# First pair of a round gathered by one-hot products between its expert products; fetched rows turned expert by expert

## The chip, the cores and the metric

One Trainium2 chip, one of its NeuronCores. The metric is the device time of one execution in microseconds (us), from a hardware measurement; less is better. PE is the matrix engine (TensorE), PEld its weight loads, DVE the vector engine, ACT the scalar engine, POOL GpSimd and SP the engine that issues most DMAs.

## What is computed

One step of a two-layer decoder on 264 tokens (256 of a prompt, 8 samples), D = 1024. What matters here is the last block of layer 1, a mixture of experts in float32:

```python
logits = (h @ w_router)
top_v, top_i = lax.top_k(logits, 2)              # 2 of 8 experts for each token
gates = softmax(top_v)
for e in range(8):
    out = out + combine[..., e:e+1] * ((silu(h @ w_gate[e]) * (h @ w_up[e])) @ w_down[e])   # 1024 -> 1408 -> 1024
```

`h` is the RMS-normed input; the weights of the eight experts are 138 MB, all read once from memory. Then the residual add and a final RMSNorm.

## The kernel before, in words

The dense layers come first (to about 633 us of the trace), then routing, then the experts. The experts are sorted by load, and each **pair** takes a large one (expert 0 of the pair, up to 96 tokens) and a small one (expert 1, up to 64); four pairs make a **round**, and with these inputs the round loop runs once. The loop over rounds is a hardware loop, the four pairs p are unrolled in it.

A pair's weights are 24 **chunks**, u = 0 to 23 (`moe_phase`): u 0 to 3 gate and 4 to 7 up of the large expert, 8 to 15 the same of the small one, 16 to 19 down of the large, 20 to 23 down of the small. A gate or up chunk is 1408 KB, a down chunk 1536 KB, the last of four 1024 KB. They pass through 8 slots in SBUF (`raw` and `wide`, four each). SP issues the load of chunk u + 8 once PE has used chunk u (`moe_used`, `slot_free`), so at most eight loads are outstanding; the DMA queue serves them in turn. PE waits for the landing (`moe_full`) before each chunk (`moe_chunk`, products on L2226, 48 PE instructions for a gate or up chunk of the large expert).

Tokens reach the experts in `xg`, features on partitions, tokens as columns. There are two ways to fill it:

- **One-hot products.** `oh` holds, for each token, a one-hot row over the slots of the experts. `ht` is h by token (split in two parts), `hts` the samples. Five products of 128 stationary columns give one feature group of 128 for one expert (L2138, L2139). Before, only the large expert of the very first pair is filled so, in `gather_first`: 40 products, groups g = 0 to 3 of ten each, in PSUM banks 2, 5, 6, 7, all ahead of the loop. ACT copies each group to `xg` (`gathered`, L1004), and chunk u < 4 needs the copies of groups 0 to u.
- **Fetched rows.** POOL writes h row by row to device memory (`h_rows`: L648, L650), and `fetch` reads by an indirect DMA the 96 and 64 rows of 4 KB that a pair's experts need into `xtok[0]` and `xtok[1]` (L639). PE turns them by transposes: `gather_small` (L2146, L2148) for the small expert of the first pair after its chunk 6, `gather_rows` (L2166) for the next pair after chunk 20, one feature at a time, large and small expert in turn. `fetch` runs once ahead of the loop and once in each pair, so five times; in the last pair it serves a next round that these inputs don't have, of which the large expert's rows alone are turned.

`slots` (L2155) is six products with `sel` that bring the gate values and token numbers of each slot to DVE (`slot_values`), once ahead of the loop for the first pair and then after each chunk 12 for the next pair. `turn` (L2238) transposes the hidden values before down, `scatter` (L2263) adds a pair's output back to the tokens, after chunk 1 of the next pair or at the end. PE enters the loop when DVE has counted the rounds (`route`, L1606): it waits for it and reads the count with a `value_load`. The order of the work on each engine is that in which the code is written.

Of the kernel before, what the change touches and what calls it, by code (L numbers as in the profile page):

```python
# [30 lines left out]
D = 1024  # L31
# [106 lines left out]
def build(nc, x_in, mem_in, pk_in, dense_in, gu_in, down_in, moe_in, lru_in, router_in, cache_in,  # L138
# [5 lines left out]
    with ctx:  # L144
# [115 lines left out]
        xtok = [at(f"xtok{e}", 4096 * e, [128, D]) for e in range(2)]  # L260
# [272 lines left out]
        def _(pool):  # L533
# [110 lines left out]
            pool.wait_ge(ga_mm, 4)  # L644
# [7 lines left out]
            pool.wait_ge(row_ready, 1)  # L652
            pool.tensor_tensor(seen[:], epsb[:], epsb[:], ALU.add).then_inc(row_seen, 1)
            pool.wait_ge(row_seen, 1)
            fetch()
            pool.wait_ge(route, 1)
            rounds = pool.value_load(cnt_i[0:1, 0:1], min_val=1, max_val=3)
            with pool.Fori(0, rounds) as r:
                with pool.Fori(0, 4) as p:
                    it = r * 4 + p  # L660
                    pool.wait_ge(row_ready, it + 2)
                    pool.wait_ge(ga_mm, it * 4 + 4)
                    pool.wait_ge(small_mm, r + 1)
                    pool.wait_ge(row_seen, it + 1)
                    pool.tensor_tensor(seen[:], epsb[:], epsb[:], ALU.add).then_inc(row_seen, 1)
                    fetch()
# [8 lines left out]
        def _(act):  # L675
# [324 lines left out]
            def gathered(n, w):  # L1000

                for g in range(4):
# [6 lines left out]
            gathered(0, CAPS[0])  # L1009
# [3 lines left out]
            with act.Fori(0, rounds) as r:  # L1013
                for p in range(4):
# [44 lines left out]

                    gate(0)  # L1060
# [9 lines left out]
                    gathered(it + 1, SLOTS if p < 3 else CAPS[0])  # L1070
# [15 lines left out]
        def _(dve):  # L1086
# [571 lines left out]
            slot_values(0, 0, (3, 4))  # L1658
            dve.wait_ge(s_hsam, 16)
            dve.tensor_tensor(hsam[0:DEC], hsam[0:DEC], hts[0:DEC].bitcast(f32), ALU.add).then_inc(h_tok, 1)  # L1660
            dve.wait_ge(s_rows, 48)
            rounds = dve.value_load(cnt_i[0:1, 0:1], min_val=1, max_val=3)
            with dve.Fori(0, rounds) as r:
                for p in range(4):
# [76 lines left out]
                    if p:  # L1741
                        scattered(r * 4 + (p - 1), False)
                    one_hots(it + 1)
# [18 lines left out]
        def _(pe):  # L1762
# [364 lines left out]
            def gather_first():  # L2127

                w = CAPS[0]
                pe.wait_ge(oh_ready, 1)  # L2130
                for g in range(4):
                    pe.wait_ge(tk_cp, max(9, 3 * g + 3))
                    for a in range(2):
                        f = slice((2 * g + a) * 128, (2 * g + a) * 128 + 128)
                        out = ps[:, gather_bank(g), a * SLOTS:a * SLOTS + w]
                        for part in range(2):
                            for i in range(2):
                                pe.matmul(out, ht[:, i, part, f], oh[:, i, 0:w], start=i == 0 and part == 0, stop=False)  # L2138
                        last = pe.matmul(out, hts[:, f], oh[:, 2, 0:w], start=False, stop=True)  # L2139
                    last.then_inc(ga_mm, 1)  # L2140
# [19 lines left out]
            def gather_rows(it, experts):  # L2160

                pe.wait_ge(xt_full, it * 32 + 64)
                for f in range(KT):
                    for e in experts:
                        c, w = (f % 2) * SLOTS + SLOT0[e], CAPS[e]
                        last = pe.transpose(ps[:, gather_bank(f // 2), c:c + w],  # L2166
                                            xtok[e][0:w, f * 128:f * 128 + 128], ident[0:w, 0:w])
                    if f % 2:
                        last.then_inc(ga_mm, 1)

            gather_first()
            pe.wait_ge(oh_ready, 2)
            pe.wait_ge(comb_ready, 1)
            slots((3, 4))
            pe.wait_ge(route, 1)
            rounds = pe.value_load(cnt_i[0:1, 0:1], min_val=1, max_val=3)
            with pe.Fori(0, rounds) as r:
                for p in range(4):
                    it = r * 4 + p

                    def moe_chunk(u):

                        kind, e, j = moe_phase(u)
                        if u == 0 and p:
                            pe.wait_ge(y_l, r * 16 + (4 * p - 2))
                        elif u == 0:
                            pe.wait_ge(scat_add, it * 8 + 8)
# [14 lines left out]
                        elif u == 20:  # L2202
                            pe.wait_ge(oht_cp, it * 2 + 4)
# [27 lines left out]
                    def turn(e):  # L2231

                        pe.wait_ge(hm_done, it * 2 + (e + 1))
                        pe.wait_ge(oht_cp, it * 2 + (2 + 2 * e))
# [7 lines left out]
                    def scatter(it, p):  # L2242
# [6 lines left out]
                        for f in range(KT):  # L2249
                            if last_pair and f == 0:  # L2250
                                pe.wait_ge(y_l, it * 4 + 2)
                            if last_pair and f == 2:
                                pe.wait_ge(ga_cp, it * 4 + 7)
# [13 lines left out]
                    for u in range(PAIR_CHUNKS):  # L2267
                        moe_chunk(u)
                        if u == 1 and p:
                            scatter(r * 4 + (p - 1), p - 1)  # L2270
                        if u == 9:
                            turn(0)
                        if u == 6 and p == 0:
                            gather_small(r)
                        if u == 12:
# [4 lines left out]
                        if u == 20:  # L2280
                            gather_rows(it, (0, 1) if p < 3 else (0,))
# [88 lines left out]
```

## Time and profile before

| | us |
|---|---|
| median of 3 runs (1001.68 to 1002.23) | 1001.85 |
| the profiled execution's own time | 1001.96 |
| its span, first to last instruction | 1000.2 |
| PE busy in the span | 971.7 |
| weight loads of PE busy | 785.1 |
| DVE busy | 533.0 |
| ACT busy | 383.1 |
| POOL busy | 106.7 |

The span is what the trace covers; 1.76 us of the execution lie outside it. Times of the trace are counted from the span's start. Matmuls are pipelined, so a busy PE is not a PE at its peak. "Granted clock" is the TensorE clock as a share of full speed (1.00 is 2.4 GHz, 0.50 is 1.2 GHz).

### The profile page before, as it was taken

Reading aid. Unit: us, or ns where it says so; the run is one execution under the profiler, and the core shown is the slowest. Engines: PE = TensorE matmul, PEld = TensorE weight load, DVE = VectorE, ACT = ScalarE, POOL = GpSimd, SP = SyncE. Lnnn points to the kernel's source line nnn. Section 1 sums busy time; section 2 is a strip of 40 time slices with the busy share of each in tenths; the row PEclk is TensorE's granted clock in tenths of the full one; section 3 lists DMA queues with packets and bytes.
Section 4 is the critical chain, followed back from the end, with each engine's and each line's share of the span. In section 5 each row is a group of like instructions: output and inputs, shape, how many; then the busy total and the mean of one; then the engine's idle time right before and its main releaser. Section 6 shows DMA issues by size and latency. Waiting matters only on the chain.

```text
span 1000.2 us, 23385 instructions
## 1 busy us (share of the span) xinstructions
PE 971.7 (97%) x9973; PEld 785.1 (78%) x9973; DVE 533.0 (53%) x939; ACT 383.1 (38%) x575; POOL 106.7 (11%) x125
## 2 busy tenths in 40 slices
PE   7999999999999999999999999999999999799985
PEld 7999999699999999999999968744654554355443
DVE  5999865478666665576896556602222221111223
ACT  6776543266555544346754334400110010020003
POOL 5222021010000000011122002210000000000000
PEclk9999999999999999999999999899999999999999
DMA  9445669945445554345556995799999999999991
GB/s 364 162 168 176 253 255 386 370 168 206 173 175 195 222 194 164 144 144 187 181 210 243 398 394 208 307 331 416 385 424 423 382 424 423 381 422 423 423 364 76
DMA packets 36138, 283.69 MB, mean 284 GB/s; under 512 B 4177, under 2 KB 4433, under 8 KB 8273
## 3 DMA queue, kind: packets, MB, share of 16 engines
q1 hardware_dynamic: 33776, 273.00, 70.2%
q0 software_dynamic: 2272, 9.37, 2.7%
q8 instruction: 72, 1.18, 0.5%
q14 instruction: 18, 0.14, 0.0%
HBM read 275.74 MB, written 6.58 MB: 282 GB/s over the span
## 4 chain that ended last, share of the span: by engine, by line
PE 83%; DMA 9%; DVE 3%; ACT 2%; issue 1%; POOL 1%; SPq 0%; POOLq 0%; DVEq 0%; ACTq 0%
PE ps L2226 23%; PE ps L1765 16%; PE ps L1766 16%; PE ps L1767 16%; DMA raw<-moe_in_dram 5%; DMA wide<-moe_in_dram 3%; PE ps L2011 1%; PE ps L2045 1%; PE ps L2031 1%; PE ps L1985 1%; PE ps L2263 1%; ACT whi L689 1%; PE ps L1910 1%; PE ps L2166 1%; DMA raw<-dense_in_dram 1%
## 5 line engine op out<-in xcount | busy, mean ns | idle before, releaser
L1098 DVE TENSOR_TENSOR wlo<-raw,whi 128x1024 fp32r<-128x1024 f32 (+1 forms) x180 | 237.8, 1338 | 84.9 <-ACT whi L689 78.7
L1765 PE MATMUL ps<-a_hi,whi 128*128 128x264 f32 x928 | 266.5, 287 | 3.0 <-DVE a_lo L1138 2.3
L1766 PE MATMUL ps<-a_lo,whi 128*128 128x264 f32 x928 | 263.8, 284 | 0.0
L1767 PE MATMUL ps<-a_hi,wlo 128*128 128x264 f32 x928 | 263.8, 284 | 0.0
L689 ACT ACTIVATE whi<-raw 128x1024 fp32r<-128x1024 f32 (+1 forms) x179 | 191.7, 1084 | 134.2 <-PE ps L1767 125.4
L1765 PEld LDWEIGHTS ps<-a_hi,whi 128*128 128x128 f32 x928 | 175.6, 189 | 5.0 <-DVE a_lo L1138 1.6
L1766 PEld LDWEIGHTS ps<-a_lo,whi 128*128 128x128 f32 x928 | 175.7, 189 | 0.3
L1767 PEld LDWEIGHTS ps<-a_hi,wlo 128*128 128x128 f32 x928 | 174.7, 188 | 0.0
L2226 PE MATMUL ps<-raw,xg 128*32 128x352 f32 x1280 | 100.0, 467 | 0.5 <-DMA raw<-moe_in_dram 0.5
L2226 PE MATMUL ps<-wide,xg 128*32 128x352 f32 x1280 | 97.7, 460 | 1.1 <-DMA wide<-moe_in_dram 1.1
L2226 PEld LDWEIGHTS ps<-raw,xg 128*32 128x32 f32 x1280 | 41.1, 112 | 53.6 <-issue 50.6
L2226 PEld LDWEIGHTS ps<-wide,xg 128*32 128x32 f32 x1280 | 40.5, 110 | 54.0 <-issue 50.7
L2226 PE MATMUL ps<-raw,hx 128*32 128x256 f32 x1056 | 60.5, 388 | 8.3 <-DMA raw<-moe_in_dram 8.3
L1034 ACT ACTIVATE hx<-ps 128x480 f32<-128x480 f32 (+3 forms) x16 | 5.6, 370 | 145.1 <-PE ps L2238 144.9
L2226 PEld LDWEIGHTS ps<-raw,hx 128*32 128x32 f32 x1056 | 34.4, 112 | 33.3 <-DMA raw<-moe_in_dram 10.2
L1673 DVE SCALAR_TENSOR_TENSOR hm<-ps,strip_v,sgm 96x352 f32<-96x352 f32 x12 | 6.3, 574 | 83.9 <-PE ps L2226 83.9
L1767 PE MATMUL ps<-h_hi,wlo 128*128 128x264 f32 x176 | 50.1, 285 | 0.0
L1765 PE MATMUL ps<-h_hi,whi 128*128 128x264 f32 x176 | 50.0, 284 | 0.0
L1766 PE MATMUL ps<-h_lo,whi 128*128 128x264 f32 x176 | 49.9, 284 | 0.0
L2226 PE MATMUL ps<-wide,hx 128*32 128x256 f32 x704 | 39.8, 380 | 0.6 <-DMA wide<-moe_in_dram 0.6
L1765 PE MATMUL ps<-xq,whi 128*128 128x264 f32 x128 | 37.0, 289 | 0.0
L1765 PE MATMUL ps<-whi,m_hi 128*128 128x256 f32 x128 | 36.6, 286 | 0.1
(344 smaller groups left out, 1509.5 us busy)
## 6 DMA issues: line engine op xcount, KB each, us to landing
raw<-dense_in_dram SPq DMA_DIRECT2D x59, 1024.0 KB, 4.9
raw<-moe_in_dram SPq DMA_DIRECT2D x32, 1408.0 KB, 19.3
wide<-moe_in_dram SPq DMA_DIRECT2D x32, 1408.0 KB, 18.7
raw<-gu_in_dram SPq DMA_DIRECT2D x22, 1024.0 KB, 4.7
raw<-moe_in_dram SPq DMA_DIRECT2D x12, 1536.0 KB, 21.8
wide<-moe_in_dram SPq DMA_DIRECT2D x12, 1536.0 KB, 26.3
raw<-cache_in_dram SPq DMA_DIRECT2D x12, 1024.0 KB, 8.5
wcache<-cache_in_dram SPq DMA_DIRECT2D x12, 1024.0 KB, 7.0
```

Source lines behind the costliest of these rows:

```text
L689: act.activation(whi[m % 4][:, 0:w], raw[:, k % RAWS, c:c + w], ACT.Copy).then_inc(hi_done, 1)
L1098: dve.tensor_tensor(wlo[m % 4][:, 0:w], raw[:, k % RAWS, c:c + w], whi[m % 4][:, 0:w].bitcast(f32), ALU.subtract).then_inc(lo_done, 1)
L1765: pe.matmul(out, w_hi, m_hi_, start=first, stop=False)
L1766: pe.matmul(out, w_hi, m_lo_, start=False, stop=False)
L1767: return pe.matmul(out, w_lo, m_hi_, start=False, stop=last)
L1910: last = pe.matmul(ps[:, 4 + 2 * (t % 2) + m, 0:T], lru_w[:, m, t], xc[:, t], start=True, stop=True)
L1985: last = pe.matmul(ps[:, 4 + h % 2, t * MEM:(t + 1) * MEM], qt[:, HT * h + d, t * 128:t * 128 + 128], kt[:, HT * h + d, :], start=d == 0, ...
L2011: last = pe.matmul(ps[32 * u:32 * u + 32, 0, 0:MEM], qm[:, j, b, :], keys[u](j * MEM), start=b < 4 and j == 0, stop=b >= 4 and j == KT - 1)
L2031: last = pe.matmul(ps[:, 2 + h % 2, d * SEQ:(d + 1) * SEQ], vt[:, m, h * 256 + d * 128:h * 256 + d * 128 + 128], ptr[h % 2][:, m], start=m ...
L2045: last = pe.matmul(ps[g:g + 32, h // 2, (h % 2) * 256:(h % 2) * 256 + 256], ptm[:, m, h, b, :], vals[u](o), start=b < 4 and m == 0 and h % ...
L2166: last = pe.transpose(ps[:, gather_bank(f // 2), c:c + w], xtok[e][0:w, f * 128:f * 128 + 128], ident[0:w, 0:w])
L2226: last = pe.matmul(out, tokens, w[:, c:c + n], start=k == 0 and (kind != "down" or a != 1), stop=k == depth - 1, skip_group_check=True)
```

## The change

- `gather_first` becomes `gather_group(g)`. Group 0 stays ahead of the loop. In the first pair group 1 comes after the loop's entry, ahead of chunk 0; group 2 after chunk 0, group 3 after chunk 1, and the first `slots` after chunk 2. ACT and DVE follow (their parts of it move into the loop).
- `gather_small` is done by one-hot products too: 40 products with 64 moving columns in place of 2 products and 8 transposes.
- The fetch ahead of the loop and that of the last pair go: three a round are left, for pairs 1 to 3. `xtok` moves to where `htok` lies, since `ht` is now needed longer.
- `gather_rows` turns all features of the large expert and then all of the small one. After chunk 20 of the last pair PE does `gather_group(0)` for a next round instead of eight transposes, and the last pair's `slots` after chunk 12 and its `slot_values` go.
- DVE's one-hots for pair 1 wait for the first pair's `small_mm`.

```diff
-        xtok = [at(f"xtok{e}", 4096 * e, [128, D]) for e in range(2)]
+        xtok = [at(f"xtok{e}", 54592 + 4096 * e, [128, D]) for e in range(2)]
...
-            pool.wait_ge(ga_mm, 4)
             pool.dma_start(hsam[0:DEC], hts[DEC:2 * DEC].bitcast(f32)).then_inc(s_hsam, 16)
...
-            pool.wait_ge(row_seen, 1)
-            fetch()
             pool.wait_ge(route, 1)
             rounds = pool.value_load(cnt_i[0:1, 0:1], min_val=1, max_val=3)
             with pool.Fori(0, rounds) as r:
-                with pool.Fori(0, 4) as p:
+                with pool.Fori(0, 3) as p:
...
-            gathered(0, CAPS[0])
+            gathered(0, (0,), CAPS[0])
...
+                    if p == 0:
+                        gathered(it, (1, 2, 3), CAPS[0])
                     gate(0)
...
+                    else:
+                        slot_values(it, 0, (3, 4))
+                        dve.wait_ge(s_rows, 48)
+                        dve.wait_ge(small_mm, r + 1)
                     one_hots(it + 1)
                     hidden(0)
                     hidden_out(0)
-                    slot_values(it + 1, (p + 1) % 4, (6, 7))
+                    if p < 3:
+                        slot_values(it + 1, p + 1, (6, 7))
...
-            def gather_small(r):
-
-                w = CAPS[1]
-                pe.wait_ge(xt_full, r * 128 + 32)
-                pe.matmul(ps[:, 7, 0:128], ident[:], ones[:], start=True, stop=True)
-                for f in range(KT):
-                    last = pe.transpose(ps[:, 7, f * w:f * w + w], xtok[1][0:w, f * 128:f * 128 + 128], ident[0:w, 0:w])
+            def gather_small():
+
+                w, c = CAPS[1], SLOT0[1]
+                for k in range(KT):
+                    f = slice(k * 128, k * 128 + 128)
+                    out = ps[:, 7, k * w:k * w + w]
+                    for part in range(2):
+                        for i in range(2):
+                            pe.matmul(out, ht[:, i, part, f], oh[:, i, c:c + w], start=i == 0 and part == 0, stop=False)
+                    last = pe.matmul(out, hts[:, f], oh[:, 2, c:c + w], start=False, stop=True)
                 last.then_inc(small_mm, 1)
...
-                for f in range(KT):
-                    for e in experts:
+                for e in range(2):
+                    for f in range(KT):
...
-            gather_first()
-            pe.wait_ge(oh_ready, 2)
-            pe.wait_ge(comb_ready, 1)
-            slots((3, 4))
+            pe.wait_ge(oh_ready, 1)
+            pe.wait_ge(tk_cp, 9)
+            gather_group(0)
             pe.wait_ge(route, 1)
...
                     for u in range(PAIR_CHUNKS):
+                        if p == 0 and u == 0:
+                            pe.wait_ge(scat_add, it * 8 + 8)
+                            gather_group(1)
+                            pe.wait_ge(tk_cp, 12)
                         moe_chunk(u)
-                        if u == 1 and p:
+                        if p == 0 and u < 2:
+                            gather_group(u + 2)
+                        if p == 0 and u == 2:
+                            pe.wait_ge(oh_ready, it + 2)
+                            pe.wait_ge(comb_ready, 1)
+                            slots((3, 4))
+                        if p == 0 and u == 6:
+                            gather_small()
+                        if p and u == 1:
                             scatter(r * 4 + (p - 1), p - 1)
                         if u == 9:
                             turn(0)
-                        if u == 6 and p == 0:
-                            gather_small(r)
-                        if u == 12:
+                        if u == 12 and p < 3:
                             pe.wait_ge(oh_ready, it + 3)
                             slots((6, 7))
                         if u == 17:
                             turn(1)
-                        if u == 20:
-                            gather_rows(it, (0, 1) if p < 3 else (0,))
+                        if u == 20 and p < 3:
+                            gather_rows(r * 3 + (p + 1))
+                        if u == 20 and p == 3:
+                            pe.wait_ge(oh_ready, it + 3)
+                            gather_group(0)
```

**PE at the entry to the loop.** Before, from the last of the forty gather products: `slots`, the loop's entry (`cnt_i` holds the count of rounds, `routed` is the semaphore `route`), chunk 0:

```order
L2139 MATMUL ps<-oh,hts 128x96
L2155 MATMUL ps<-sel,oh 96x148 [waits combine_weights,onehot_ready]
L2155 MATMUL ps<-sel,oh 96x148 x2
L2155 MATMUL ps<-sel,oh 128x148 x3
L2176 TENSOR_LOAD cnt_i [waits routed]
L2176 ISA x2
L2177 UNCONDITIONAL_BRANCH
L2177 ISA
L2189 ISA [waits scatter_added]
L2206 ISA [waits gather_copied]
L2226 MATMUL ps<-raw,xg 32x352 [waits moe_chunk_in0]
L2226 MATMUL ps<-raw,xg 32x352 x23
```

With the change, from the end of group 0:

```order
L2178 TENSOR_LOAD cnt_i [waits routed]
L2178 ISA x2
L2179 UNCONDITIONAL_BRANCH
L2179 ISA
L2138 MATMUL ps<-oh,ht 128x96 [waits scatter_added]
L2138 MATMUL ps<-oh,ht 128x96 x3
L2139 MATMUL ps<-oh,hts 128x96
L2138 MATMUL ps<-oh,ht 128x96 x4
L2139 MATMUL ps<-oh,hts 128x96
L2189 ISA [waits tok_major_copied]
L2207 ISA [waits gather_copied]
L2227 MATMUL ps<-raw,xg 32x352 [waits moe_chunk_in0]
```

Group 1, ten products, now stands behind the wait for `routed` and the entry to the loop and ahead of chunk 0, and `slots` is gone from here.

**PE between chunks 6 and 7 of the first pair**, before:

```order
L2226 MATMUL ps<-wide_57,xg 32x352 x23
L2145 ISA
L2146 MATMUL ps<-ones,ident 128x128 [waits slot_tokens_in]
L2148 MATMUL ps<-ident,xtok_141 128x64 x8
L2226 MATMUL ps<-wide_58,xg 32x352 [waits moe_chunk_in7]
```

and with the change (the third and fourth rows stand there seven times more, and then the fifth follows):

```order
L2227 MATMUL ps<-wide_57,xg 32x352 [waits moe_chunk_in6]
L2227 MATMUL ps<-wide_57,xg 32x352 x23
L2150 MATMUL ps<-oh,ht 128x64 x4
L2151 MATMUL ps<-oh,hts 128x64
L2227 MATMUL ps<-wide_58,xg 32x352 [waits moe_chunk_in7]
```

Forty products that wait for nothing new stand where one product and eight transposes waited for the fetched rows.

## Rows read from the trace of the kernel before

**Rows 1.** The page: granted clock and GB/s moved, in 40 slices of 25 us

```profile
PEclk9999999999999999999999999899999999999999
...
GB/s 364 162 168 176 253 255 386 370 168 206 173 175 195 222 194 164 144 144 187 181 210 243 398 394 208 307 331 416 385 424 423 382 424 423 381 422 423 423 364 76
```

**Rows 2.** Stretches: busy us (instructions) of PE, PEld, DVE, ACT, POOL; clock; DMA share; GB/s

```profile
670.00:680.00 10.00, 10.00 (x138) 4.51 (x130) 0.90 (x2) 0.60 (x1) 0.00 (x0) 1.00 1.02 426
700.00:710.00 10.00, 10.00 (x179) 6.14 (x175) 2.82 (x5) 0.66 (x2) 0.00 (x0) 1.00 1.00 330
```

**Rows 3.** Waits of PE, 646 to 984 us: us in total, times, longest

```profile
PE ps L2226 <- DMA raw<-moe_in_dram: 8.7, 5, 3.8
PE ps L2226 <- DMA wide<-moe_in_dram: 1.7, 3, 0.8
```

**Rows 4.** Loads issued at 623.97, 653.10, 679.12, 760.36, 932.52: KB, us to landing

```profile
raw<-moe_in_dram SPq DMA_DIRECT2D x1, 1408.0 KB, 6.2
...
raw<-moe_in_dram SPq DMA_DIRECT2D x1, 1408.0 KB, 6.8
...
wide<-moe_in_dram SPq DMA_DIRECT2D x1, 1408.0 KB, 9.1
...
wide<-moe_in_dram SPq DMA_DIRECT2D x1, 1408.0 KB, 14.8
...
raw<-moe_in_dram SPq DMA_DIRECT2D x1, 1536.0 KB, 22.2
```

**Rows 5.** Timeline, entry to the loop: start, us, engine, line, instruction, [idle before]

```profile
640.56 0.61 PE L2138 MATMUL ps<-oh,ht 128*128 128x96 f32 x4
...
643.77 0.18 DVE L1606 TENSOR_TENSOR comb_e<-m,m 128x24 f32<-128x24 f32 x1
...
644.36 0.28 PE L2139 MATMUL ps<-oh,hts 128*128 128x96 f32 x1
...
645.69 1.37 PE L2155 MATMUL ps<-sel,oh 128*96 128x148 f32 x6 [1.05 <-DVE sel L1618]
...
646.99 2.57 PE L2226 MATMUL ps<-raw,xg 128*32 128x352 f32 x16
```

**Rows 6.** Stretches at the two falls of the clock, columns as in rows 2

```profile
641.00:644.50 3.50, 3.50 (x33) 3.50 (x32) 3.19 (x23) 1.74 (x7) 0.00 (x0) 1.00 0.45 189
644.50:651.25 6.75, 5.70 (x40) 2.71 (x43) 6.54 (x33) 1.82 (x3) 1.70 (x3) 0.50 0.42 155
955.25:958.50 3.25, 3.25 (x36) 1.67 (x32) 0.00 (x0) 0.00 (x0) 0.00 (x0) 0.50 1.00 301
```

**Rows 7.** Timeline, DVE's entry to the loop

```profile
654.13 0.19 POOL L653 TENSOR_TENSOR seen<-epsb 128x1 f32<-128x1 f32 x1 [1.64 <-DMA h_rows<-hsam]
...
655.23 0.46 DVE L1571 TENSOR_TENSOR oh<-iot,rk 128x288 fp32r<-128x288 f32 x1 [3.55 <-issue]
```

**Rows 8.** Timeline, PE: small expert turned, slots, fetched rows turned

```profile
674.10 0.49 PE L2146 MATMUL ps<-ones,ident 128*128 128x128 f32 x2
674.52 0.71 PE L2148 MATMUL ps<-ident,xtok 64*128 64x64 f32 x8
...
691.87 0.81 PE L2155 MATMUL ps<-sel,oh 128*96 128x148 f32 x6
...
717.88 3.54 PE L2166 MATMUL ps<-ident,xtok 96*128 96x96 f32 x16
```

**Rows 9.** Timeline, PE, end of the last pair

```profile
948.85 2.57 PE L2226 MATMUL ps<-wide,xg 128*32 128x352 f32 x32 [0.28 <-DMA wide<-moe_in_dram]
954.79 9.66 PE L2226 MATMUL ps<-raw,hx 128*32 128x256 f32 x144 [3.37 <-DMA raw<-moe_in_dram]
...
974.65 0.88 PE L2166 MATMUL ps<-ident,xtok 96*128 96x96 f32 x8
...
978.87 4.52 PE L2226 MATMUL ps<-wide,hx 128*32 128x256 f32 x80 [0.62 <-DMA wide<-moe_in_dram]
983.33 0.39 PE L2263 MATMUL ps<-oht,a_hi 96*128 96x264 f32 x1
```

More of the change, by code:

```diff
@@ L658, in _ @@
             with pool.Fori(0, rounds) as r:
-                with pool.Fori(0, 4) as p:
-                    it = r * 4 + p
+                with pool.Fori(0, 3) as p:
+                    it, fetched = r * 4 + p, r * 3 + p
                     pool.wait_ge(row_ready, it + 2)
                     pool.wait_ge(ga_mm, it * 4 + 4)
-                    pool.wait_ge(small_mm, r + 1)
-                    pool.wait_ge(row_seen, it + 1)
+                    pool.wait_ge(row_seen, fetched + 1)
                     pool.tensor_tensor(seen[:], epsb[:], epsb[:], ALU.add).then_inc(row_seen, 1)
@@ L997, in _, with gathered @@
                         step(0, DOWN0 + j, down_done(j))
-            def gathered(n, w):
-                for g in range(4):
+            def gathered(n, groups, w):
+                for g in groups:
                     act.wait_ge(ga_mm, n * 4 + (g + 1))
@@ L1069, in _ @@
                     y_hi_moved()
-                    gathered(it + 1, SLOTS if p < 3 else CAPS[0])
+                    if p < 3:
+                        gathered(it + 1, range(4), SLOTS)
+                    else:
+                        gathered(it + 1, (0,), CAPS[0])
                     y_hi_halves()
@@ L2125, in _, with gather_group @@
             token_major(3)
-            def gather_first():
+            def gather_group(g):
                 w = CAPS[0]
[L2130 to L2140, printed above, removed]
-            def gather_small(r):
-                w = CAPS[1]
-                pe.wait_ge(xt_full, r * 128 + 32)
-                pe.matmul(ps[:, 7, 0:128], ident[:], ones[:], start=True, stop=True)
-                for f in range(KT):
-                    last = pe.transpose(ps[:, 7, f * w:f * w + w], xtok[1][0:w, f * 128:f * 128 + 128], ident[0:w, 0:w])
+                for a in range(2):
+                    f = slice((2 * g + a) * 128, (2 * g + a) * 128 + 128)
+                    out = ps[:, gather_bank(g), a * SLOTS:a * SLOTS + w]
+                    for part in range(2):
+                        for i in range(2):
+                            pe.matmul(out, ht[:, i, part, f], oh[:, i, 0:w], start=i == 0 and part == 0, stop=False)
+                    last = pe.matmul(out, hts[:, f], oh[:, 2, 0:w], start=False, stop=True)
+                last.then_inc(ga_mm, 1)
+            def gather_small():
[3 more added lines that the diff above has]
+                    out = ps[:, 7, k * w:k * w + w]
+                    for part in range(2):
+                        for i in range(2):
+                            pe.matmul(out, ht[:, i, part, f], oh[:, i, c:c + w], start=i == 0 and part == 0, stop=False)
+                    last = pe.matmul(out, hts[:, f], oh[:, 2, c:c + w], start=False, stop=True)
                 last.then_inc(small_mm, 1)
@@ L2158, in slots, with gather_rows @@
                 last.then_inc(oht_mm, 1)
-            def gather_rows(it, experts):
-                pe.wait_ge(xt_full, it * 32 + 64)
-                for f in range(KT):
-                    for e in experts:
+            def gather_rows(fetched):
+                pe.wait_ge(xt_full, fetched * 32)
+                for e in range(2):
+                    for f in range(KT):
                         c, w = (f % 2) * SLOTS + SLOT0[e], CAPS[e]
@@ L2167, in gather_rows @@
                                             xtok[e][0:w, f * 128:f * 128 + 128], ident[0:w, 0:w])
-                    if f % 2:
-                        last.then_inc(ga_mm, 1)
-            gather_first()
-            pe.wait_ge(oh_ready, 2)
-            pe.wait_ge(comb_ready, 1)
-            slots((3, 4))
+                        if e and f % 2:
+                            last.then_inc(ga_mm, 1)
+            pe.wait_ge(oh_ready, 1)
+            pe.wait_ge(tk_cp, 9)
+            gather_group(0)
             pe.wait_ge(route, 1)
@@ L2202, in moe_chunk @@
                         elif u == 20:
[L2203 removed]
+                            if p < 3:
+                                pe.wait_ge(oht_cp, it * 2 + 4)
                             pe.wait_ge(hm_done, it * 2 + 2)
```

11 lines of the change are left out of this document (3 added, 8 removed).

## Prediction

> **What bounds the kernel now.** I read first the page's slices, for who is busy where the change acts. From 650 us on the clock is at full speed nearly throughout, and the DMA engines move 420 to 424 GB/s in most slices, with dips to about 382 and 364 [rows 1]. Narrower stretches show what a dip is: 426 GB/s at 670 to 680 us, 330 at 700 to 710, the DMA engines fully busy in both [rows 2]. The second is where the rows fetched for the next pair arrive. So the fetches cost DMA time, and more than their bytes. Then the waits: from 646 to 984 us PE waited eight times for a weight load, 10.4 us together [rows 3]. Last the loads themselves, from issue to landing: one with little ahead of it takes 6.2 to 6.8 us, that issued at 679.12 takes 9.1, that at 760.36 takes 14.8, that at 932.52 takes 22.2 [rows 4]. That growing number is a queue: **from about 657 us to the end the weight stream never stands still**, and PE, a little faster than it, meets it at the end, with waits of 0.28, 3.37 and 0.62 us in the last pair [rows 9]. So the time is set by when the stream starts, by how long it starves in the first pair (where few loads are queued), by the bytes in it, and by PE's work after the last long wait. PE's work in the middle costs nothing while the queue is long.
>
> The other place is the entry to the loop. The clock was 1.00 up to 644.5 us and then 0.50 for 6.75 us [rows 6]. It fell while PE was still in the gather products, with no idle ahead of it: the last of them starts at 644.36 [rows 5]. PE then waits 1.05 us for DVE, does `slots` in 1.37 us at half clock (0.81 us elsewhere, [rows 8]) and starts chunk 0 at 646.99. SP issues the first new load when chunk 0 is used, at 653.10 [rows 4].
>
> **Step 1, the entry.** Group 1 needs the loop's entry, and that needs DVE's `route`, at 643.77 + 0.18 = 643.95 [rows 5]. What PE's `value_load` and branch cost can't be seen before, as they lie beside `slots`. The nearest row is DVE's same entry: released by the landing that also releases POOL at 654.13, its first instruction is at 655.23, 1.1 us later [rows 7]; nothing is the lower end. I take 1.1: group 1 starts at 645.05. A product costs (644.36 - 640.56) / 34 = 0.112 us [rows 5], a group of ten 1.12 us at full clock. With the stretch of `slots` at half clock (1.37 / 0.81 = 1.7) to twice as long it is 1.9 to 2.2 us, and chunk 0 starts at 647.1, 0.1 us later than before. I take the same half clock till 651.25, since PE is now idle for 4 us where it was in gathers, so **+0.1 us**. Had the clock stayed full, chunk 0 would start at 646.2 and last 3.5 us, 3 us earlier: the lower end. The upper end is +1.
>
> **Step 2, the first pair's chunks come apart.** From the first new load to that issued after chunk 7 it is 679.12 - 653.10 = 26.02 us [rows 4]. Added in between: groups 2 and 3, 2 x 1.12; `slots`, 0.8 [rows 8]; the small expert's 40 products at 0.112, 4.5 us; removed: the nine instructions that did it, 674.10 to 675.23, 1.1 us [rows 8]. Sum **+6.4 us**. No row has a product with 128 stationary and 64 moving columns. Transposes with 64 columns run at 0.71 / 8 = 0.09 us, which would make 3.6 us; 0.112 is the other end, and I take it since stationary and rows are the same. The Trainium skill, "TensorE: Matmul & The Clock Gate", section "LDWEIGHTS (loading the stationary operand)", has a load's time depend on its columns alone, columns / 1.2 ns: 107 ns for 128 of them, 4.3 us for the forty, and the sum 0.2 us lower. The rows don't fully bear it out: 64 rows load faster than 128 at the same 128 columns.
>
> **Step 3, what the stream makes of it.** The load of chunk 15 is issued at 679.12 + 0.1 + 6.4 = 685.6. Before, it had a queue ahead of it (9.1 us, landing at 688.2). With the fetch ahead of the loop gone and the issues 3.5 us and more apart, against 1408 KB / 426 GB/s = 3.4 us for a load, there is none: it lands 6.2 us after its issue [rows 4], at 691.8. **+3.6 us** for the whole stream behind it; with 6.8 it is +4.2. The first fetch is thus paid back only as queue that isn't there. Covers: from here on the loads queue as before, PE releasing them faster than they land, and at 760.36 the queue was still 14.8 - 6.2 = 8.6 us long against the 2.9 us that PE loses more than the stream.
>
> **Step 4, hidden.** `gather_rows` takes 3.54 us for 16 transposes with the experts in turn; eight large alone take 0.88 and eight small 0.71 [rows 8, 9]. Three times 1.95 us less on PE, 5.9 us. Also gone in the last pair is `slots`, 0.8 us. All of it lies ahead of PE's waits for the stream and becomes wait: **0**. If that cover were gone it would be worth up to 6.7 us. ACT's and DVE's moved parts have their input a chunk ahead. DVE's one-hots for pair 1 now wait for `small_mm`, about 4 us before the end of chunk 7; they take 0.9 us, and `hidden` queued behind them needs chunk 7 in any case: 0.
>
> **Step 5, the last pair.** The stream is 3.6 us late up to chunk 15, needed at 948.85. The next load, 1536 KB and 3.7 us by its bytes, let PE start 5.9 us later, at 954.79 [rows 9]: **-2.2 us** for the fetch that no longer mixes with it. The Trainium skill, "DMA: Bandwidth & Descriptors", gives 435 GB/s as the ceiling in section "Bandwidth"; by that the fetch's 655 KB cost 1.5 us and the sum is 0.7 us higher. The dips speak for more. So PE starts at 956.2. From there PE has 28.54 us of its own to 983.33: less 0.62 us of wait at 978.87, as the remaining loads come 3.7 us apart and PE takes longer; less **1.6 us**, half of the 3.25 us of half clock at 955.25 to 958.5 [rows 6], since the wait in front shrinks from 3.37 to about 1.3 us; plus 1.12 - 0.88 = 0.24 us for ten products instead of eight transposes. That is 26.6, and the end is at 982.8.
>
> **Sum:** +3.6 - 2.2 - 0.6 - 1.6 + 0.2 = **-0.6 us**. The profiled execution took 1001.96 us, 0.11 more than the median, so 1001.36 there and **1001.2 us** as a median. By the ends of the terms: -3 (entry), -0.9 (64 columns), +0.6 (6.8 us landing), +0.7 (fetch), +1.6 (clock not won back): 997.3 to 1004.1.
>
> **Rivals.** A measurement of this kernel can tell about 0.2% from no change, 2.0 us.
>
> (a) *Slower: the clock falls in the small expert's gather.* At 644.5 it fell after 4 us of just such products, without a wait; now 4.5 us of them with still fewer moving columns stand between chunks 6 and 7. Against it: the 3.54 us of transposes at 717.88 left the clock alone, and chunks stand on both sides. At half clock for 3.25 us, as at 955.25, PE loses 1.6 us ahead of chunk 15's load, and the whole stream passes it on: 1002.8, still no difference. For 6.75 us, as at 644.5, it loses 3.4 us: **1004.6**. The point from which it is slower is 5.2 us of half clock.
>
> (b) *Faster: chunk 0 is released earlier.* If the break between group 0 and group 1 leaves the clock at full speed or it returns with chunk 0, the stream starts 3 us earlier and all passes on: **998.2**. Against it: before, the clock stayed at half for 4.3 us of chunk 0 itself, from 646.99 to 651.25.
>
> (c) *The turned rows don't get cheaper.* If the alternation of experts isn't what makes `gather_rows` dear, PE stays 5.9 us behind. It had 10.4 us of waits to give, so the end is the same: 1001.2.
>
> **Chances.** Forecast, with (c) in it, 0.60. (a) 0.24, half of it over the 2 us. (b) 0.16. Inside the forecast, by its own ends, 0.06 lies beyond 2 us faster and 0.05 beyond 2 us slower. Faster by over 0.2%: 0.16 + 0.06 = 0.22. Slower: 0.12 + 0.05 = 0.17. Within: 0.61. The range that leaves out a tenth on each side reaches to (b) below and nearly to (a) above: 998.2 to 1004.2.
>
> **What the profile would show.** Step 1: group 1 at about 645, chunk 0 at 647, first new load at 653.2. Step 2: the load of chunk 15 at 685.6, a gap of about 8 us between chunk 6's end and chunk 7's end. Step 3: issue to landing near 6.2 us for all loads of the first pair. Step 4: `gather_rows` in 1.6 us, PE's waits in pairs 1 to 3 longer by some 4 us. Step 5: no wait of more than 1.5 us ahead of down in the last pair, clock 1.00 there. A clock of 0.50 near 682 us is (a). Wrong altogether would be a stream with pauses after 700 us, or no waits at its end.

## The result, and the profile after

| | before | changed |
|---|---|---|
| median of 5 runs each, on the same chip, us | 1002.11 (1001.68 to 1003.51) | 1005.75 (1004.98 to 1007.32) |
| the profiled execution's own time | 1001.96 | 1004.98 |
| its span | 1000.2 | 1003.2 |
| PE busy in the span | 971.7 | 972.6 |
| weight loads of PE busy | 785.1 | 787.4 |
| DVE / ACT / POOL busy | 533.0 / 383.1 / 106.7 | 531.2 / 381.6 / 101.6 |

The ratio is 1.0038, 95% interval 1.0027 to 1.0049. The changed kernel is **slower, by 3.6 us**; the forecast was 0.6 us faster.

**The entry.** The timeline of PE in the changed kernel (start, us, engine, line, instruction, idle before), where [rows 5] had the gather and `slots`:

```profile
640.54 0.28 PE L2139 MATMUL ps<-oh,hts 128*128 128x96 f32 x1
644.63 0.68 PE L2138 MATMUL ps<-oh,ht 128*128 128x96 f32 x4 [3.82 <-issue]
645.11 0.41 PE L2139 MATMUL ps<-oh,hts 128*128 128x96 f32 x1
...
646.52 6.41 PE L2227 MATMUL ps<-raw,xg 128*32 128x352 f32 x48
652.86 0.65 PE L2138 MATMUL ps<-oh,ht 128*128 128x96 f32 x4
```

PE is idle for 3.82 us, does group 1 in about 1.9 us and chunk 0 in 6.4 us, where chunks at full clock take 3.6 to 3.8.

**The gather of the small expert.** The same timeline between chunks 6 and 7, where [rows 8] had one product and eight transposes:

```profile
671.78 6.10 PE L2227 MATMUL ps<-wide,xg 128*32 128x352 f32 x80
677.81 0.63 PE L2150 MATMUL ps<-oh,ht 128*128 128x64 f32 x4
...
682.19 0.28 PE L2151 MATMUL ps<-oh,hts 128*128 128x64 f32 x1
682.40 5.45 PE L2227 MATMUL ps<-wide,xg 128*32 128x352 f32 x48
687.66 2.55 PE L2227 MATMUL ps<-raw,xg 128*32 128x352 f32 x32
```

The forty products take 682.40 - 677.81 = 4.59 us, and **chunk 7 behind them takes 5.3 us in place of 3.6**. Stretches of 1 us say why (PE busy, instructions, granted clock, DMA share, GB/s):

```profile
681.00:682.00 1.00, 1.00 (x12) 1.00 0.92 394
682.00:683.00 1.00, 1.00 (x13) 0.82 1.16 496
683.00:684.00 1.00, 1.00 (x14) 0.50 0.70 287
684.00:685.00 1.00, 1.00 (x12) 0.50 0.19 68
685.00:686.00 1.00, 1.00 (x12) 0.50 0.16 68
686.00:687.00 1.00, 1.00 (x16) 0.97 0.00 0
```

The clock is at half (1.2 GHz) from about 682.6 to 686, though PE was never idle. The last column shows the DMA engines running dry, since SP may issue the load of chunk 15 only when chunk 7 is done; the gather and the half clock both put that off. The loads issued at 653.16, 688.05, 936.87 and 939.25, us to landing (compare [rows 4]):

```profile
raw<-moe_in_dram SPq DMA_DIRECT2D x1, 1408.0 KB, 6.2
...
wide<-moe_in_dram SPq DMA_DIRECT2D x1, 1408.0 KB, 6.3
...
wide<-moe_in_dram SPq DMA_DIRECT2D x1, 1408.0 KB, 19.3
raw<-moe_in_dram SPq DMA_DIRECT2D x1, 1536.0 KB, 20.6
```

From the first new load to that of chunk 15 it is now 34.9 us (26.0 before). Chunk 15 lands at 694.3, 6.1 us later than before. From here on the stream doesn't stand still, and in the last pair chunk 15 lands at 956.2, 7.3 us later than before.

**The rows of pair 1, and the last pair.** PE's timeline, beside [rows 8, 9]:

```profile
726.82 1.52 PE L2169 MATMUL ps<-ident,xtok 96*128 96x96 f32 x16
...
956.19 2.57 PE L2227 MATMUL ps<-wide,xg 128*32 128x352 f32 x32 [0.80 <-DMA wide<-moe_in_dram]
959.89 7.98 PE L2227 MATMUL ps<-raw,hx 128*32 128x256 f32 x144 [1.12 <-DMA raw<-moe_in_dram]
...
979.30 7.11 PE L2227 MATMUL ps<-wide,hx 128*32 128x256 f32 x128
986.35 0.39 PE L2262 MATMUL ps<-oht,a_hi 96*128 96x264 f32 x1
```

The 16 transposes take 1.52 us instead of 3.54. In the last pair down starts 959.89 - 956.19 = 3.7 us after chunk 15 (5.9 before), with a wait of 1.12 us, and the clock is at 1.00 through it. The first scatter product stands at 986.35, 3.02 us later than the 983.33 of before, which is the whole difference of the two profiles.

The waits of PE for loads hardly changed in total, 646 to 984 us (us in total, times, longest; [rows 3] of before: 8.7 and 1.7):

```profile
PE ps L2227 <- DMA raw<-moe_in_dram: 7.9, 4, 4.2
PE ps L2227 <- DMA wide<-moe_in_dram: 2.8, 3, 1.2
```

Ahead of the last pair they grew from 6.2 to 8.0 us, and in it they shrank. In the longest of them, 4.16 us, the clock fell once more (columns as above, after the stretch's length); the kernel before waits 3.84 us at that place and has no fall:

```profile
873.80:880.60 6.80, 4.67 (x44) 0.50 1.00 336
```

That fall costs nothing at the end: the loads issued around it still take over 20 us to land, and the stream is 7.2 us late at 862 and 6.5 us late at 898.

### The profile page after: what moved, and what is told of

It reads as the page before. It is cut to its first block, busy times and chain, and to the rows that moved or that the text cites. A ratio compares the mean times of both kernels' runs of the same rounds, so it can differ in the third digit from the quotient of the medians.

```text
span 1003.2 us, 23401 instructions
## 1 busy us (share of the span) xinstructions
PE 972.6 (97%) x9999; PEld 787.4 (78%) x9999; DVE 531.2 (53%) x924; ACT 381.6 (38%) x572; POOL 101.6 (10%) x120
## 4 chain that ended last, share of the span: by engine, by line
PE 85%; DMA 8%; DVE 3%; ACT 2%; issue 1%; SPq 0%; POOL 0%; POOLq 0%; DVEq 0%; ACTq 0%
PE ps L2227 24%; PE ps L1768 17%; PE ps L1769 17%; PE ps L1770 17%; DMA raw<-moe_in_dram 7%; PE ps L2048 1%; PE ps L2014 1%; PE ps L2034 1%; PE ps L1988 1%; PE ps L2262 1%; PE ps L1913 1%; DMA x<-x_in_dram 1%; ACT whi L684 1%; DVE wlo L1098 1%; PE ps L2239 1%
```

## The experiments

Theory C: the change loses what the gather of the small expert costs ahead of chunk 15's load, its own 4.6 us and 1.7 us of half clock behind it. The kernel before was timed along with each, and its median was 1002.22 to 1002.27 us in all of them; ratios are to it. Differences from the changed kernel are to its first median, 1005.75 us. "Landing" is that of chunk 15 in the first pair (688.2 before, 694.3 changed).

### The forty products in four blocks of ten

```diff
-                        if p == 0 and u == 6:
-                            gather_small()
+                        if p == 0 and 3 <= u <= 6:
+                            gather_small((2 * u - 6, 2 * u - 5))
```

> The changed kernel with one edit: the forty products of the small expert's gather are no longer in one block after chunk 6 but in four blocks of ten, after chunks 3, 4, 5 and 6. Theory C (the block pulls the clock down): no fall of the clock near chunk 7, which takes 3.6 us instead of 5.3; the load of chunk 15 is issued 33 to 33.5 us after the first new load instead of 34.9, and the time is 1.7 us under the changed kernel, that is about 1.9 us over before. Rival P (the clock doesn't matter, only the products' own 4.5 us do): the time of the changed kernel, 3.6 us over before.

Measured: 1003.40 us (1002.16 to 1004.86), ratio 1.0010 [1.0000, 1.0019]: 2.4 us less than the changed kernel, with the same instructions in another order. The stretches that held the fall:

```profile
679.00:682.00 3.00, 3.00 (x38) 1.00 0.86 317
682.00:685.00 3.00, 3.00 (x44) 1.00 0.85 308
685.00:688.00 3.00, 3.00 (x46) 1.00 0.69 218
```

No fall. From the first new load to chunk 15's it is 33.9 us, 1.0 less than in the changed kernel and not 1.7, as each of four blocks costs about 1.4 us between two issues (4.9 us against 3.55). In this profile the first new load also went out 1.4 us earlier, at 651.8 (the half clock at the entry ended before 649), and yet chunk 15 landed at 694.0, as its load took 8.3 us from its issue and not 6.3: 2 us of what PE gained are a queue by then. So the gain of the profile shows later, in the last pair (953.5 against 956.2), and how much of it is the missing fall the trace alone does not tell; the times do.

### The small expert of the first pair from its own 64 fetched rows

```diff
+                fetch((1,))
...
-                for k in range(KT):
-                    f = slice(k * 128, k * 128 + 128)
-                    out = ps[:, 7, k * w:k * w + w]
...
+                pe.wait_ge(xt_full, r * 112 + 16)
+                pe.matmul(ps[:, 7, 0:128], ident[:], ones[:], start=True, stop=True)
+                for f in range(KT):
+                    last = pe.transpose(ps[:, 7, f * w:f * w + w], xtok[1][0:w, f * 128:f * 128 + 128], ident[0:w, 0:w])
```

> The changed kernel with the small expert of the first pair filled from fetched rows again (nine instructions after chunk 6 instead of forty products); its 64 rows alone are fetched, inside the round, after the first slot values. Theory S (all passes through the distance from the first new load to that of chunk 15): the distance falls from 34.9 to about 29.7 us, the load of chunk 15 lands 3.5 to 5 us earlier than in the changed kernel, and the end follows one for one: 1 to 3 us under before. Rival M (the change loses its time by groups 2, 3 and slots between the chunks, not by the small expert): 2 us or more over before.

Measured: 999.99 us (998.12 to 1000.92), ratio 0.9974 [0.9965, 0.9984]. It is 5.8 us under the changed kernel and **2.2 us under the kernel before**. The loads are 29.7 us apart, chunk 15 lands at 690.9, and PE doesn't wait for the rows:

```profile
678.14 0.49 PE L2151 MATMUL ps<-ones,ident 128*128 128x128 f32 x2
678.56 0.71 PE L2153 MATMUL ps<-ident,xtok 64*128 64x64 f32 x8
679.20 3.76 PE L2229 MATMUL ps<-wide,xg 128*32 128x352 f32 x48
```

So this one part of the change costs more than the whole of it loses, and the rest of it, taken together, is a gain.

### Five of the forty products

```diff
-                for k in range(KT):
+                for k in range(1):
```

It leaves out 35 of the small expert's products; seven of eight feature groups of its input stay unfilled.

> The changed kernel with five of the forty products of the small expert's gather in the first pair. It leaves out 35 products, so seven of the eight feature groups of that expert's input are not filled. Theory C (in the changed kernel the forty products cost their own 4.6 us and in addition 1.7 us of half clock in chunk 7, both ahead of chunk 15's load and passed on by the stream): distance from the first new load to chunk 15's 34.9 - 4.0 - 1.7 = 29.2 us, no clock of 0.50 near 683, and chunk 15's landing about 4.5 to 5.5 us earlier (it then has a short queue ahead of it, so not all of 5.7), time 1000.3 to 1001.3. Rival Q (the stream and not PE sets the landing of chunk 15 once the loads stand closer): landing only 2 to 3 us earlier, time 1002.7 to 1003.7. Rival D (the clock falls there whatever stands between the chunks): distance 31, clock 0.50 near 683, time 1002 to 1003.

Measured: 1000.55 us (999.66 to 1002.47), ratio 0.9986 [0.9975, 0.9996], 5.2 us under the changed kernel, within theory C's range. The loads are 29.3 us apart (29.2 expected), the clock is at 1.00 from 673 to 688. Landing 690.7, 3.6 us earlier and not 4.5 to 5.5: the load took 8.2 us from its issue, so some 2 us of what PE gains are a queue by then. It is not rival Q's 2 to 3 either. With rows fetched or nearly nothing in its place, the gather of the small expert is worth 5 to 6 us.

### Products in PE's idle time at the entry

```diff
             gather_group(0)
+            for i in range(28):
+                pe.matmul(ps[:, 6, 0:T], a_lo[:, 0, 0:128], a_hi[:, 1], start=True, stop=True)
             pe.wait_ge(route, 1)
```

> The changed kernel with 28 products of its own operands (128 stationary, 264 moving columns, into PSUM bank 6, read by nobody) on PE between group 0 and the wait for `routed`, where PE idled for 3.8 us. It prices what the half clock at the entry costs. Theory F (the clock is at 0.50 there because PE does little between the two groups, and chunk 0 pays for it): with the gap filled the clock stays at 1.00 through group 1 and chunk 0, chunk 0 takes about 3.5 us in place of 6.4, the first new load is issued at about 650 in place of 653.2, the whole stream is 3 us earlier, and the time about 1002.7 (3 us under the changed kernel, level with the kernel before). Rival G (the fall at about 645 comes whatever PE does, as in the kernel before, where it fell with no idle ahead of it): chunk 0 still runs at 0.50, first load at 653.2 or up to 0.5 later, time 1005.5 to 1006.2.

Measured: 1003.45 us (1000.38 to 1004.33), ratio 1.0007 [0.9996, 1.0018], 2.3 us under the changed kernel. The entry:

```profile
640.23 3.65 PE L2178 MATMUL ps<-a_hi,a_lo 128*128 128x264 f32 x28
644.22 0.64 PE L2138 MATMUL ps<-oh,ht 128*128 128x96 f32 x4 [0.34 <-issue]
...
645.46 3.76 PE L2229 MATMUL ps<-raw,xg 128*32 128x352 f32 x48
```

Theory F holds: chunk 0 in 3.76 us, clock 1.00 from 641 to 656, first new load at 649.4, 3.7 us earlier. The time gains 2.3 us of them and not the 3 of the forecast. Part of it is lost again, and the stretches show where:

```profile
676.00:679.00 3.00, 3.00 (x24) 0.79 1.01 422
679.00:682.00 3.00, 3.00 (x23) 0.50 0.50 214
682.00:685.00 3.00, 3.00 (x32) 0.57 0.04 15
685.00:688.00 3.00, 3.00 (x48) 1.00 0.44 86
```

The fall in the small expert's gather came while the products still ran (their first group of four takes 0.63 us, the last 1.04), and it lasted 6.8 us, twice as long as in the profile above of the changed kernel. The loads were 36.5 us apart, and the landing at 693.0 was only 1.3 us earlier.

The other profiles bear out the first half of theory F. The three kernels with the fill have no fall at the entry. All nine profiles without it have one, beginning between 642.2 and 646.2 and 3.4 or 6.8 us long; in three of them it began while PE was idle. The four profiles with the old entry have it with 1.05 us of idle time, and in that of the kernel before it began ahead of it. So the long idle time is not the only way to a fall, and what the falls have in common stays open.

### Both falls taken away

Both edits above (blocks of ten, 28 products at the entry) in one kernel.

> The changed kernel with both of its stretches of half clock taken away at once: the 28 products between group 0 and the wait for `routed`, and the small expert's forty products in four blocks of ten after chunks 3 to 6. Theory C+F (the two falls of the clock are what the change lost against its own arithmetic, and they add): clock at 1.00 from 641 to 690, first new load at 649.4, chunk 15's at about 683 (33.5 later), its landing at 690.5 to 691.5, time 1000.0 to 1001.2, so 2.3 to 3.3 us under the version with the blocks alone (1003.40) and with the fill alone (1003.45). Rival T (with the loads going out earlier the stream and not PE sets chunk 15's landing, so the second 3 us is lost in a queue): landing no earlier than 692.5, time 1002 to 1003. Rival M (the fall moves to another place of the first pair, as it came 5 us earlier and lasted 3.5 us longer with the fill): clock 0.50 for 3 us or more between 655 and 690, time 1002 to 1004.

Measured: 1001.37 us (1000.49 to 1002.45), ratio 0.9996 [0.9987, 1.0005]; the clock is at 1.00 in every stretch from 638 to 688, first new load at 649.6, chunk 15's 34.0 later, landing 690.9. As C+F had it but for 0.2 us in the time and 0.5 in the distance; rivals T and M fall. **Taking both falls away brings 4.4 us** (4.2 against the timing of the changed kernel below, 1005.59), and the two add: the fill brings 2.0 us on top of the blocks, the blocks 2.1 on top of the fill. Without them it is level with the kernel before, not faster.

### The changed kernel once more

> The changed kernel itself once more, beside the run above. It tells how much of the differences between one profile and the next is the kernel. If the falls of the clock belong to the kernel: clock 0.50 near 646 to 652 and for 3 us or more between 678 and 688, first new load at 653.2 within 0.5, chunk 15's 34.5 to 35.5 later, the stream 6 to 7.5 us behind the kernel before at the last pair, time 1005.2 to 1006.2, ratio 1.003 to 1.004. If they are chance: no fall near 683 or one at another place, and a time under 1004.5. The drift of the stream from chunk 16's landing to the last pair (0.9 us in the first profile of this kernel) should be the same again if it has a cause in the kernel, and otherwise anything from -1 to +1.6, as in the other runs.

Measured: 1005.59 us (1003.46 to 1006.19), ratio 1.0031 [1.0019, 1.0043]. It is slower by as much as the first time, but the falls lie otherwise. At the entry the clock was back at about 649 (652 in the first profile), and in the gather (1 us each):

```profile
679.00:680.00 1.00, 1.00 (x10) 0.92 0.83 315
680.00:681.00 1.00, 1.00 (x7) 0.50 0.87 349
...
685.00:686.00 1.00, 1.00 (x12) 0.50 0.05 23
686.00:687.00 1.00, 1.00 (x12) 0.67 0.00 0
```

First new load at 651.8 (1.4 us earlier than in the first profile), half clock from 679.8 to about 686.7 (6.8 us, twice as long), loads 36.5 us apart, and the landing at 694.3 again. The falls come in both profiles, and the third, near 874, too; where they begin and how long the second lasts shifts between executions, and here the two shifts cancelled. "First new load at 653.2 within 0.5" and "34.5 to 35.5 later" were missed.

### The kernel before with the rows turned expert by expert

```diff
-                for f in range(KT):
-                    for e in experts:
+                for e in experts:
+                    for f in range(KT):
```

> The kernel before with the fetched rows turned expert by expert and nothing else. Theory S: PE saves 2 us in each of three pairs and every microsecond of it becomes wait for weights further on; the time is within 0.5 us of before. Rival PE (PE's work in the middle counts): 4 to 6 us under before.

Measured: 1001.50 us (1000.60 to 1003.79), ratio 1.0001 [0.9992, 1.0010]. By the ratio it is within the 0.5 us of the forecast; its median is 0.7 us lower. The 16 transposes take 1.52 us, and PE's waits for `raw` grow from 8.7 us to:

```profile
PE ps L2226 <- DMA raw<-moe_in_dram: 12.9, 5, 3.9
```

Cheaper on PE by 6 us in three pairs, and worth nothing that shows in the time: 4.2 us became waits, and in the longest of them, at 868, the clock fell for 6.8 us, as it does in the changed kernel.

### The kernel before without the last pair's work for a next round

```diff
-                with pool.Fori(0, 4) as p:
+                with pool.Fori(0, 3) as p:
...
-                        if u == 12:
+                        if u == 12 and p < 3:
...
-                            gather_rows(it, (0, 1) if p < 3 else (0,))
+                        if u == 20 and p < 3:
+                            gather_rows(it, (0, 1))
```

It leaves out the last pair's fetch, `slots`, `slot_values`, transposes and copies to `xg`, which only a next round would use.

> The kernel before without the last pair's work for a next round: no fetch, no slots products, no slot values, no transposes, no copies to xg (a second round, which these inputs don't have, would find nothing). Theory S: the load of the last pair's chunk 16 lands 2.2 us earlier, PE's wait ahead of it shrinks from 3.4 to about 1.2 us, the clock stays at 1.00 there, the wait of 0.6 us at the end goes, as do 0.9 us of transposes: 4.5 to 5.3 us under before. Rival H (the last fetch runs beside loads that arrive in time anyway): within 1 us of before.

Measured: 997.20 us (996.51 to 997.43), ratio 0.9949 [0.9936, 0.9963], 5.0 us less. PE's timeline:

```profile
947.24 2.57 PE L2229 MATMUL ps<-wide,xg 128*32 128x352 f32 x32 [0.80 <-DMA wide<-moe_in_dram]
950.93 7.98 PE L2229 MATMUL ps<-raw,hx 128*32 128x256 f32 x144 [1.11 <-DMA raw<-moe_in_dram]
```

3.7 us from one load to the next, where the kernel before has 5.9, and full clock behind the wait: just what the changed kernel shows. In this profile the first new load was 2.2 us earlier too (650.9), so the times, not this one trace, give the price. The wait at the end, which was expected to go, is there and longer (1.25 us, 0.62 before). The change does ten products where this kernel does none, so it has most of these 5.0 us and not all.

### The kernel before with a first fetch of 64 rows

```diff
-            fetch()
+            fetch((1,))
```

The 96 rows left out are used by nobody.

> The kernel before with the fetch ahead of the loop cut to the small expert's 64 rows (262 KB); the 96 rows of the large expert that it also brings are used by nobody, since that expert is filled by one-hot products. It measures what fetched rows cost the stream in the first pair, apart from anything on PE. Theory R (rows fetched into a busy stream cost more than their bytes): 393 KB less, at 426 GB/s 0.9 us by bytes, and by the dip of the stream in later pairs up to 2 us; the loads of the first pair land 1 to 2 us earlier, chunk 15's at about 686.5 in place of 688.2, time 1000.2 to 1001. Rival N (the first pair's stream starves on PE's use of the chunks and not on bytes): landings unchanged from chunk 15 on, time 1002.0 +- 0.4.

Measured: 1001.11 us (1000.48 to 1003.09), ratio 0.9991 [0.9981, 1.0001], 1.2 us less; the interval just reaches 1. Chunk 15's load took 7.5 us to land, not 9.1, a queue 1.6 us shorter, where 393 KB at 426 GB/s are 0.9 us. It speaks for theory R, whose 1000.2 to 1001 it missed by 0.1; the first new load went out 1.5 us earlier by its half clock, so the earlier landing, 685.2, is only half the fetch.

The last pair's fetch is whole here, and what it does to the loads of down shows plainly, as the clock stayed at 1.00 until 959.2:

```profile
951.12 4.09 PE L2226 MATMUL ps<-raw,hx 128*32 128x256 f32 x72 [1.62 <-DMA raw<-moe_in_dram]
957.97 5.78 PE L2226 MATMUL ps<-raw,hx 128*32 128x256 f32 x72 [2.76 <-DMA raw<-moe_in_dram]
```

PE waits for the first chunk of down and again, longer, for the second.

### Fetched rows and a filled entry

The kernel with the small expert's 64 fetched rows and the 28 products at the entry.

> The version with the small expert of the first pair from its 64 fetched rows (999.99 us) and the 28 products between group 0 and the wait for `routed`. If theory F of the run before holds, chunk 0 takes 3.5 us and the first new load goes out 3 us earlier, and with a stream that is not yet queued there all of it passes on: about 997. But its fetch starts only when `h_rows` is written (the rows landed before chunk 7 was due): if that makes PE wait after chunk 6, 1 to 2 us are lost again: 998 to 999. If F falls (rival G): 1000.0 to 1000.5.

Measured: **997.37 us (996.72 to 998.13), ratio 0.9950 [0.9933, 0.9967]**, 4.9 us under the kernel before and 8.4 under the changed one. First new load 649.8, chunk 15's 29.7 later, landing 687.6, clock 1.00 in every stretch looked at from 638 to 688, and no wait for the rows. It does all the work of the reference, for a next round too.

## Why the prediction was wrong

**Step 1, the entry: right in this profile, by luck to the tenth.** Group 1 at 644.63 (645.05 forecast), chunk 0 at 646.52 (647.1), first new load at 653.16 (653.2). Filling the idle time took the half clock away. But the second profile of the same kernel had the load at 651.8; over the five profiles with the new entry it is 651.8 to 653.5, over the four with the old one 650.9 to 653.1, so +0.1 can't be told from +1 or -1. I had taken +0.1 as if it were exact, and left the entry's upper end of 1 us out of the sum of the ends, which would have been 1005.1 and not 1004.1.

**Step 2, the distance: here it failed.** Forecast +6.4 us, measured +8.9. The gaps between the issues give the terms. Groups 2 and 3 took 4.92 - 3.55 = 1.37 us each and not 1.12, as a group between chunks also costs the change from one to the other (+0.5 together). `slots` 0.87 against 0.8. The forty products 4.59 against 4.5, 0.115 us each; the 64 columns bought nothing. The Trainium skill, "TensorE: Matmul & The Clock Gate", section "LDWEIGHTS (loading the stationary operand)", with 107 ns for 128 columns, gives 4.3 us: nearer than the 3.6 us of the transposes, and still short of the measured 4.59. And **1.7 us is chunk 7 at half clock, which the sum didn't have**. That was rival (a), priced at 1.6 us for 3.25 us of half clock: mechanism, place and first price were right, its chance of 0.24 was too low, and I let the short price decide that it would still be "no difference". The second profile has its other price: 6.8 us of half clock, loads 36.5 us apart, and that execution took 1004.77, where (a) said 1004.6. My argument against it, that 3.54 us of transposes left the clock alone, was from another kind of work.

One reading ahead of this sum is wrong too: that 64 rows load faster than 128. In the profile of the kernel before, a weight load for a transpose takes 0.14 us with 64, 96 or 128 rows, and one for a product of `gather` 0.19 us. The difference lies between transposes and products and not between 64 and 128 rows. Only the lower end, 0.9 us less, rested on it.

**Step 3, the stream: mechanism right, size wrong with step 2.** Forecast 6.2 us from issue to landing, measured 6.3; so chunk 15 came 6.1 us late and not 3.6, by the 2.5 us of step 2. The DMA engines moved next to nothing from 684 to 689. The sign "near 6.2 us for all loads of the first pair" failed: those of chunks 9 to 14 took 6.7 to 8.7 us. It was the pause of 10 us ahead of chunk 15's load that left no queue; where the pause is shorter that load takes 7.3 to 8.3 us (blocks, five products, fetched rows).

**From the first pair to the last: not in the sum.** The stream was 6.1 us late in the first pair and 7.3 in the last. The second profile has 6.0 and 7.1. In the other kernels the same difference goes from -1.1 (blocks) over +0.2, +0.3 and +0.7 (the three with the fill) to +1.5 (five products). What makes it stays open.

**Step 4, hidden: right.** 1.52 us, and the same edit alone moved nothing (1.0001). Rival (c) falls. Of the 4 us by which the waits ahead of the last pair should have grown, 1.8 came; PE was 2.5 us further behind than forecast.

**Step 5, the last pair: right in size, one term for half a reason.** The fetch -2.2 (5.9 to 3.7), the wait of 0.62 gone, clock 1.00. From 959.89 to the scatter it is 26.46 us, forecast 26.6. But a shorter wait and a full clock alone would not have won the 1.6 us. These are the loads of down's second chunk, issued at 934.87 before and at 941.60 with the change:

```profile
raw<-moe_in_dram SPq DMA_DIRECT2D x1, 1536.0 KB, 25.2
...
raw<-moe_in_dram SPq DMA_DIRECT2D x1, 1536.0 KB, 21.9
```

Before, it landed at 960.07, 5.3 us after the first chunk of down, and PE at half clock came to it at about 960.4. At full clock PE would have been there 3.9 us after 954.79 (a chunk's 72 products), at 958.7, and would have waited 1.4 us, an estimate from these rows; the kernel with the smaller first fetch shows such a wait, of 2.76 us. With the change it lands 3.7 us after the first. So the fetch held up two loads, the first by 2.2 us and the second by 1.6, and half clock hid the second; the prediction's sum came out since both went with the fetch. For the fetch the Trainium skill's ceiling of 435 GB/s ("DMA: Bandwidth & Descriptors", section "Bandwidth") would have given 1.5 us; 2.2 was measured in the changed kernel and again in the kernel before without the last pair's work.

The sum against the profiled 1004.98: 1001.36 + 1.7 (clock) + 0.7 (groups, `slots`, forty products) + 1.2 (stream) = 1005.0. The median is 0.8 higher than that execution. Rival (b) didn't come by itself. The filled entry shows that its 3 us ahead of the first load were there (3.7), and that 2.0 to 2.6 us of them reached the time, in three pairs of kernels with and without the fill.

## What to carry to other kernels

Where loads wait for slots that PE frees, PE's work before the queue is built is paid nearly in full, and with it the clock behind it: split a block of small products between the main ones, or leave the work to a transfer. An idle stretch of PE ahead of a critical chunk can be worth filling with products that nobody reads (here 2.0 to 2.6 us). A clock term read from one profile is one draw: here the same kernel gave 3.4 and 6.8 us of half clock. Work for an iteration that does not come is the first thing to look for when it lies between the loads that the end waits for.

## What the runs showed of the hardware

- The clock fell to 0.50 3.4 to 4.8 us after the start of the forty one-hot products with 64 moving columns (three profiles), though PE was busy all the time, and stayed there 3.4 us in one execution and 6.8 in another of the same kernel. With the same products in blocks of ten between chunks it didn't fall (two profiles).
- It also fell during or just after PE's idle 3.8 us at the entry (five profiles), and not with 3.65 us of products of 264 columns there (three).
- Transposes of 96 and 64 rows in turn take 3.54 us for 16, one kind after the other 1.52 us.
- A fetch of 655 KB between loads of 1536 KB held one up by 2.2 us and the next by 1.6 more, of which 1.5 us are its bytes at 426 GB/s.
